# A new order of the opening of a retention/Hyena layer on eight cores: filter norms, first contractions and sums of squares

## The chip, the cores and the metric

One Trainium2 chip, all 8 cores, one launch. Each core runs the same program on its own slab of tokens and exchanges nothing with the others. The metric is the device time of the slowest core in microseconds (us); lower is better. All spans and starts below are of the slowest core of the profiled execution, core 1, counted from its first instruction.

## The reference, cut to what matters

A diffusion backbone layer. The part that the change touches is the adaLN-modulated RMSNorm, the first projection of its result into the Hyena branch with its short convolution, and the implicit filters of the long convolution with their L1 norm:

```
h = rmsnorm(x, norm1) * (1 + scale1) + shift1          # scale1, shift1 = columns of silu(c) @ w_ada + b_ada
hu = h @ w_in[:, 2048:3584]; u = short_conv3(hu, conv_w, conv_b)
# filters, for two orders, forward and backward lags
z = [t, cos(bands*ang), -sin(bands*ang)]
f = sin(freq * (z @ w1 + b1)); f = sin(freq * (f @ w2 + b2)); f = (f @ w3) * exp(-t*|deltas|)
k = concat(fwd, 0, flip(bwd[1:])); k = k / sum(|k|, axis=lags)
y = irfft(rfft(u) * rfft(k)) + u * bias
```

After it come retention, the gates, the output projection and a SwiGLU FFN with a final RMSNorm; the change leaves them as they are, but for one table load in the FFN's last norm.

## The kernel before

Tokens stand in three sets of 512 columns: a, b and c. A single list, `ORDER` (made by `stage_order`), is written out by hand. Each entry is a stage, such as `("eo", i, o)`, and each of the five engines has a function for those stages in which it takes part; an engine runs its functions in the order of the list, one after the other, and waits where a function has a `wait_ge`. So an entry that waits holds up all later entries of its engine, whatever they need.

The opening runs through these stages:

- `z`: the two sine layers. TensorE multiplies, VectorE reduces the argument (three instructions), ScalarE takes the sine.
- `win i`: ScalarE writes the decay window of block i (`WINB`, two buffers). There are 10 blocks of 128 lags (`LAGS`): 2 for the prompt filters "c", 8 for the long ones "s".
- `eo i,o`: for block i and order o TensorE makes two 128x512 tiles in PSUM, and VectorE multiplies each with the window into `EO` (L1177).
- `mx i,o` and `norm i,o`: ScalarE takes the absolute value of both tiles (L901), VectorE their maximum, which with even and odd parts is half the sum of two absolute lags (L1185), and TensorE adds up over lags with a column of ones (L461).
- `sums f,o`: ScalarE copies the row of sums (L908), TensorE turns it into columns by 8 small products (L468), VectorE inverts and scales (L1191 to L1196), and GpSimd makes the bias row and its two bfloat16 halves (L1549 to L1553; the step "lo").
- `decay`: small tables of the retention decays, with ScalarE and VectorE in turn (L882 to L886, L1163 to L1170).
- `sq`, `ss`, `rms`: squares of x, their sum over the features by a matrix of ones (float32 products, L513), and the inverse root by ScalarE (L936, L939). For sets a and b GpSimd squares (L1578) and TensorE adds all eight tiles; for set c ScalarE squares (L930), GpSimd adds into `NAC` (L1570) and TensorE makes one product.
- `ada i`, `mod1`: columns of the modulation; `hx`: x times scale column times inverse root, by VectorE (L1250); `h`: plus shift, to bfloat16, by ScalarE (L951).
- `hu t,ch`: the projection, 12 chunks for each set, 8 products each (L531); `cv`: the short convolution (L554 to L556); `kd o,f,b`: the spectra of the filters, 16 products and 2 narrow ones for "s" (L500 to L504), evicted by ScalarE (L919) and combined by VectorE; `trp`, `trm`: folded transposes; `fwd`, `prod`: the forward transform of the signal and its product with the spectra (L600, L1273 to L1281); `inv1`: the inverse (L615).

In this kernel the whole filter part with its norms, `sums` and `kd "c"` stands ahead of the first `hu`. The chunk loop then has in each turn a pair `hu a`, `hu b`, one `kd "s"` (order 0 in turns 0 to 3, order 1 in turns 4 to 7), `cv`, `trp`/`trm`, and in turns 8 to 11 two `fwd` and a `prod`. The loads are issued at the start: x of set a from SyncE's queue, x of set b once the first of four w_ada pieces has landed, and from GpSimd's queue the third filter layer (`PWE`), w_ada 0 to 3 and the three thirds of the projection's weights (`WHU`).

## Time and profile before

| | |
|---|---|
| median of 3 runs | 999.73 us (997.18 to 1012.05) |
| the profiled execution | 997.72 us |
| its slowest core's span | 996.0 us (the eight: 982.4 to 996.0) |
| TensorE, VectorE, ScalarE, GpSimd busy | 91%, 46%, 37%, 16% of the span |
| first product of `hu` | 105.7 us |

The time outside the span is 1.7 us. A TensorE product of 512 columns starts 0.22 us after the one ahead of it at full clock and 0.43 us at half; the shown duration (0.38 and more) is that of one product through a pipeline. "PEclk" is the granted clock as a share of full speed.

### The profile page before, as it was taken

To read this page: it belongs to the slowest core of one execution; us is meant where nothing else is said; L and a number is where in the kernel's file an instruction comes from. 1 tells how busy PE (TensorE), PEld (TensorE's weight loads), DVE (VectorE), ACT (ScalarE), POOL (GpSimd) and SP (SyncE) were. 2 spreads that over 40 slices of the span, in tenths; PEclk is the share of its full clock that TensorE was granted. 3 is DMA by queue.
4 is the path that set the end of the run, shared out by engine and by line. 5 is a ranking of instruction groups with operands and counts; after the bars stand their busy time and mean duration, and the time that the engine had idled before them with its cause. 6 is when DMAs were issued, how large, how long until landed. Compare 5 with 4: busy or idle time off the path is not lost.

```text
span 996.0 us, 14588 instructions; the slowest of 8 cores (982.4 to 996.0 us)
## 1 busy us (share of the span) xinstructions
PE 902.8 (91%) x4750; PEld 423.1 (42%) x4750; DVE 461.2 (46%) x868; ACT 373.2 (37%) x644; POOL 156.6 (16%) x262
## 2 busy tenths in 40 slices
PE   3486999999968899979987999999999999999994
PEld 1133344544533455445433444444444444444442
DVE  4778535455325816746557654531122222323224
ACT  1645455553752336456246453431113111131111
POOL 4245463322426010100000100200000000000000
PEclk9987799999999999999989999999999999999998
DMA  9991511307869692392313099999220002100022
GB/s 167 203 177 27 171 64 43 117 1 85 101 81 131 97 123 43 88 162 48 128 63 107 14 201 194 196 158 162 53 60 1 32 32 71 36 12 32 32 84 95
DMA packets 76913, 91.98 MB, mean 92 GB/s; under 512 B 3016, under 2 KB 54920, under 8 KB 76586
## 3 DMA queue, kind: packets, MB, share of 16 engines
q0 software_dynamic: 50032, 45.88, 33.8%
q1 hardware_dynamic: 26810, 45.18, 14.4%
q8 instruction: 41, 0.67, 0.3%
q14 instruction: 30, 0.25, 0.1%
HBM read 121.19 MB, written 15.73 MB: 137 GB/s over the span
## 4 chain that ended last, share of the span: by engine, by line
PE 79%; DVE 9%; DMA 5%; issue 3%; ACT 3%; POOL 0%; DVEq 0%; SPq 0%; ACTq 0%; POOLq 0%
PE ps L837 23%; PE ps L848 11%; PE ps L791 7%; PE ps L531 6%; PE ps L678 5%; PE ps L818 4%; PE ps L500 3%; PE ps L807 3%; PE ps L600 3%; DMA arena<-w_ho 2%; PE ps L671 2%; PE ps L615 1%; PE ps L513 1%; DMA arena<-w_ada 1%; PE ps L628 1%
## 5 line engine op out<-in xcount | busy, mean ns | idle before, releaser
L837 PE MATMUL ps<-arena 128*128 128x512 bf16 x1056 | 228.9, 379 | 0.0
L837 PEld LDWEIGHTS ps<-arena 128*128 128x128 bf16 x1056 | 103.3, 98 | 125.7 <-issue 1.7
L1505 DVE TENSOR_TENSOR arena<-ps,arena 128x512 bf16<-128x512 f32 x66 | 45.6, 692 | 165.0 <-PE ps L837 165.0
L848 PE MATMUL ps<-arena 128*128 128x512 bf16 x528 | 114.4, 379 | 0.0
L1122 ACT ACTIVATE arena<-ps 128x512 f32<-128x512 f32 x66 | 39.3, 595 | 146.8 <-PE ps L837 146.5
L791 PE MATMUL ps<-arena 128*128 128x512 bf16 x384 | 92.1, 396 | 2.2 <-ACT arena L1104 2.2
L1111 ACT ACTIVATE arena<-arena 128x512 f32<-128x512 f32 x48 | 30.2, 630 | 142.7 <-DVE arena L1481 123.7
L1481 DVE SCALAR_TENSOR_TENSOR arena<-ps,sm,arena 128x512 f32<-128x512 f32 x48 | 36.0, 751 | 98.6 <-PE ps L848 82.5
L848 PEld LDWEIGHTS ps<-arena 128*128 128x128 bf16 x528 | 51.7, 98 | 62.2
L678 PE MATMUL ps<-arena 128*128 128x512 bf16 x288 | 68.4, 385 | 1.6 <-DVE arena L1313 1.6
L531 PE MATMUL ps<-arena 128*128 128x512 bf16 x288 | 68.1, 388 | 1.7 <-DVE sm L1201 1.7
L791 PEld LDWEIGHTS ps<-arena 128*128 128x128 bf16 x384 | 38.3, 101 | 49.6 <-issue 10.1
L1454 DVE SCALAR_TENSOR_TENSOR arena<-arena,ps 128x512 f32<-128x512 f32 x48 | 32.0, 684 | 39.3 <-PE ps L807 30.8
L807 PE MATMUL ps<-arena 128*128 128x512 bf16 x192 | 45.4, 379 | 0.8 <-DMA arena<-w_ho 0.8
L1104 ACT ACTIVATE arena<-ps 128x512 f32<-128x512 f32 x48 | 28.0, 594 | 43.3 <-PE ps L791 36.3
L531 PEld LDWEIGHTS ps<-arena 128*128 128x128 bf16 x288 | 28.2, 100 | 34.9 <-issue 5.4
L818 PE MATMUL ps<-arena 128*128 128x512 bf16 x192 | 42.2, 379 | 0.5 <-DVE arena L1461 0.5
L1679 POOL DMA_DIRECT2D arena<-w_f x12 | 10.5, 902 | 193.0 <-DVE arena L1481 143.6
L678 PEld LDWEIGHTS ps<-arena 128*128 128x128 bf16 x288 | 27.4, 99 | 31.1 <-issue 4.0
L984 ACT ACTIVATE arena<-ps,sm 128x512 bf16<-128x512 f32 x36 | 25.8, 745 | 26.6 <-PE ps L556 20.3
L1051 ACT CAST arena<-ps 128x512 bf16<-128x512 f32 x36 | 20.9, 585 | 39.5 <-PE ps L678 27.6
L500 PE MATMUL ps<-arena 128*128 128x512 bf16 x136 | 34.4, 394 | 0.7 <-DVE sm L1191 0.7
(224 smaller groups left out, 1251.0 us busy)
## 6 DMA issues: line engine op xcount, KB each, us to landing
arena<-w_in POOLq DMA_DIRECT2D x11, 1024.0 KB, 19.7
arena<-w_f POOLq DMA_DIRECT2D x10, 1024.0 KB, 32.2
arena<-w_ada POOLq DMA_DIRECT2D x16, 512.0 KB, 9.8
arena<-xT SPq DMA_DIRECT2D x3, 2048.0 KB, 19.6
arena<-xT SPq DMA_DIRECT2D x24, 256.0 KB, 5.2
x1s<-arena SPq DMA_DIRECT2D x24, 256.0 KB, 7.3
arena<-x1s SPq DMA_DIRECT2D x24, 256.0 KB, 2.7
yT<-arena SPq DMA_DIRECT2D x24, 256.0 KB, 2.0
```

What stands on the lines that cost most here:

```text
L500: ins = pe.matmul(ps, lhsT=tab[:, q, n, :], rhs=EO[o][2 * i + q // 2], start=n == 0, stop=n == nT - 1 and q != 0)
L531: ins = pe.matmul(ps, lhsT=WHU[:, k, ch * 128:(ch + 1) * 128], rhs=HT[t][:, k, :], start=k == 0, stop=k == 7)
L678: ins = pe.matmul(ps, lhsT=w[:, k, h * 128:(h + 1) * 128], rhs=HT[t][:, k, :], start=k == 0, stop=k == 7)
L791: ins = pe.matmul(ps, lhsT=w[oc // 4][:, k, oc % 4 * 128:(oc % 4 + 1) * 128], rhs=HT[t][:, k, :], start=k == 0, stop=k == 7)
L807: ins = pe.matmul(ps, lhsT=w[:, k, oc * 128:(oc + 1) * 128], rhs=src[:, k, :], start=k == 0, stop=k == 3)
L818: ins = pe.matmul(ps, lhsT=WO[:, k, oc * 128:(oc + 1) * 128], rhs=MIXT[:, k, :], start=k == 0, stop=k == 7)
L837: ins = pe.matmul(ps, lhsT=w[cb][:, k, c:c + 128], rhs=HT[t][:, k, :], start=k == 0, stop=k == 7)
L848: ins = pe.matmul(ps, lhsT=WF2[k][:, oc * 128:(oc + 1) * 128], rhs=UT[:, k, :], start=k == 0, stop=k == 21)
L1122: act.activation(out=SA[ch % 2], in_=B["fa", t, ch], func=AF.Silu).then_inc(A.sem, 1); A("fa", t, ch)
L1454: v.scalar_tensor_tensor(out=tg, in0=tg, scalar=1.0, in1=B["y", t, oc, i], op0=ALU.add, op1=ALU.mult).then_inc(V.sem, 1); V("m", t, oc, i)
L1481: v.scalar_tensor_tensor(out=out, in0=B[stage, t, oc], scalar=g, in1=old, op0=ALU.mult, op1=ALU.add).then_inc(V.sem, 1); V(what, t, oc)
L1505: v.tensor_tensor(out=UT[:, ch, :], in0=B["fb", t, ch], in1=SA[ch % 2], op=ALU.mult).then_inc(V.sem, 1); V("ut", t, ch)
```

## The change

It moves stages of the opening and gives some of them to other engines; the list after the chunk loop stays.

- The first two windows stand ahead of `z`, the last third of the second sine layer after the first filter block's first half. `PWO` (the third layer with the sign of the second half) is made before `z`, not after it.
- In the block loop of 10 turns nothing of the norm is left. In it stand now: squares of a (ScalarE) and their sum (GpSimd, `NAC`) in turns 0 and 1, `decay` in turn 3, the norm of a, `ada 0,1` and `mod1` in turn 4, `hx a` in 5 and 6, `ada 2,3` and `h a` in 7, squares of b (ScalarE) with their sum over tiles by TensorE in 8 and 9, and `hu a,0` in 8. Then `rms b`, `hu a,1`, `hx b` and `h b` in turn, `hu b,0` and `hu b,1`.
- The maxima are taken after that, in turns 0 and 1 of the chunk loop, of tile pairs at once: for order 0 VectorE clears the sign bit of 1024 columns and takes the maximum, for order 1 ScalarE takes the absolute value (also 1024 columns). All 20 results are kept (`MX`), and `norm` and `sums` follow in turns 1 and 2. The bias row of `sums` is made by VectorE in place of GpSimd. `kd "c"` comes in turn 3, `kd "s"` in turns 3 to 10, `fwd` in 9 to 12.
- `hx` multiplies by the inverse root alone; `h` applies scale and shift, both as columns. The transforms of set c's norm stand one turn later.
- A table load of ScalarE stands ahead of the first square of the last norm, not behind the last.

```
 def stage_order():
-    o = [("z", 1, 0), ("z", 1, 1), ("z", 2, 0), ("z", 1, 2), ("z", 2, 1), ("z", 2, 2), ("decay",), ("win", 0), ("win", 1)]
-    o += [("sq", "a", k) for k in range(4)]
...
+    o = [("win", 0), ("win", 1), ("z", 1, 0), ("z", 1, 1), ("z", 2, 0), ("z", 1, 2), ("z", 2, 1), ("mask",)]
+    for i in range(10):
+        o.append(("eo", i, 0))
+        if i == 0:
+            o.append(("z", 2, 2))
+        o.append(("eo", i, 1))
         if i < 8:
             o.append(("win", i + 2))
+        if i < 2:
+            o += [("sq", "a", k) for k in range(4 * i, 4 * i + 4)]
+        if i == 3:
+            o += [("decay",)]
         if i == 4:
+            o += [("rms", "a"), ("ada", 0), ("ada", 1), ("mod1",)]
+        if i in (5, 6):
+            o += [("hx", "a", k) for k in range(4 * i - 20, 4 * i - 16)]
+        if i == 7:
+            o += [("ada", 2), ("ada", 3)] + [("h", "a", k) for k in range(8)]
         if i in (8, 9):
             for k in range(4 * i - 32, 4 * i - 28):
+                o += [("sq", "b", k), ("ss", "b", k)]
+        if i == 8:
+            o += [("hu", "a", 0)]
+    o += [("rms", "b"), ("hu", "a", 1)] + [("diag", ch) for ch in range(2)]
     for k in range(8):
+        o += [("hx", "b", k), ("h", "b", k)]
+    o += [("hu", "b", 0), ("hu", "b", 1)]
+    terms = [(f, n) for f, n in LAGS]
+    side = {0: [("mx", f, o, n) for f, n in terms[:5] for o in range(2)],
+            1: [("norm", f, o, n) for f, n in terms[:2] for o in range(2)] + [("sums", "c", 0), ("sums", "c", 1)] + [("norm", f, o, n) for f, n in terms[2:4] for o in range(2)] + [("mx", f, o, n) for f, n in terms[5:] for o in range(2)],
+            2: [("norm", f, o, n) for f, n in terms[4:] for o in range(2)] + [("sums", "s", 0), ("sums", "s", 1)] + [("sq", "c", k) for k in range(4)],
+            3: [("kd", 0, "c", 0), ("kd", 1, "c", 0)] + [("sq", "c", k) for k in range(4, 8)], 4: [("rms", "c")],
+            5: [("hx", "c", k) for k in range(4)], 6: [("hx", "c", k) for k in range(4, 8)],
+            7: [("h", "c", k) for k in range(4)], 8: [("h", "c", k) for k in range(4, 8)]}
     for ch in range(15):
+        if 1 < ch < 12:
+            o += [("hu", "a", ch), ("hu", "b", ch)]
         if ch < 12:
-            o += [("hu", "a", ch), ("hu", "b", ch), ("halo", ch)]
+            o.append(("halo", ch))
         if ch < 10:
             o.append(("diag", ch + 2))
-        if ch < 4:
-            o.append(("kd", 0, "s", ch))
+        if ch == 3:
+            o += side.pop(3)
+        if 3 <= ch < 7:
+            o.append(("kd", 0, "s", ch - 3))
...
-        if 8 <= ch < 12:
-            o += [("fwd", 0, 2 * ch - 16), ("fwd", 0, 2 * ch - 15), ("prod", 0, ch - 8)]
+        if 9 <= ch < 13:
+            o += [("fwd", 0, 2 * ch - 18), ("fwd", 0, 2 * ch - 17), ("prod", 0, ch - 9)]
         o += side.get(ch, [])
...
     def scalar_program(act):
         def z(layer, b):
+            table("silu_and_others")
...
         def win(i):
+            table("natural_log_exp_and_others")
...
+        def mx(f, o, n):
+            if o == 0:
+                return
+            m = LAGS.index((f, n))
+            if m == 0:
+                act.wait_ge(P.sem, P["rms", "b"])
+            if m >= 2:
+                act.wait_ge(V.sem, V[("mx", LAGS[m - 2][0], 1, LAGS[m - 2][1])])
+            act.activation(out=ABE[o][m % 2], in_=R[:, 69120 + 1024 * m:70144 + 1024 * m], func=AF.Abs).then_inc(A.sem, 1); A("abs", m)
...
-            act.activation(out=HT[t][:, k, :], in_=XT[t][:, k, :], func=AF.Identity, bias=colm[:, k, GROUP[t]:GROUP[t] + 1], scale=1.0).then_inc(A.sem, 1); A("h", t, k)
+            act.activation(out=HT[t][:, k, :], in_=XT[t][:, k, :], func=AF.Identity, bias=colm[:, k, g:g + 1], scale=A1[:, k, g:g + 1]).then_inc(A.sem, 1); A("h", t, k)
...
         def square(name, t, x, oc):
             act.wait_ge(V.sem, V[name, t, oc])
+            if name == "x2" and oc == 0:
+                table("natural_log_exp_and_others")
...
     def vector_program(v):
+        def mx(f, o, n):
+            m = LAGS.index((f, n))
+            if m == 0 and o == 0:
+                v.wait_ge(A.sem, A["h", "b", 7])
+            ab = ABE[o][m % 2]
+            if o == 0:
...
+                v.tensor_scalar(out=ab.bitcast(mybir.dt.uint16), in0=R[:, 46592 + 1024 * m:47616 + 1024 * m].bitcast(mybir.dt.uint16), scalar1=0x7FFF, scalar2=None, op0=ALU.bitwise_and).then_inc(V.sem, 1); V("abs", m)
+                v.wait_ge(V.sem, V["abs", m])
+            else:
+                v.wait_ge(A.sem, A["abs", m])
+            v.tensor_tensor(out=MX[f, o, n], in0=ab[:, 0:512], in1=ab[:, 512:1024], op=ALU.max).then_inc(V.sem, 1); V("mx", f, o, n)
...
         def sums(f, o):
...
+            v.tensor_tensor(out=b, in0=SROW[o][0:1, :], in1=HYB[0:1, o * 512:(o + 1) * 512], op=ALU.mult).then_inc(V.sem, 1); V("bsr", f, o)
+            v.wait_ge(V.sem, V["bsr", f, o])
+            v.tensor_copy(out=hi, in_=b).then_inc(V.sem, 1); V("hi", f, o)
+            v.wait_ge(V.sem, V["hi", f, o])
+            v.tensor_tensor(out=lo, in0=b, in1=hi, op=ALU.subtract).then_inc(V.sem, 1); V("lo", f, o)
...
-            v.scalar_tensor_tensor(out=x, in0=x, scalar=A1[:, k, GROUP[t]:GROUP[t] + 1], in1=NRS[t], op0=ALU.mult, op1=ALU.mult).then_inc(V.sem, 1); V("hx", t, k)
+            v.tensor_tensor(out=x, in0=x, in1=NRS[t], op=ALU.mult).then_inc(V.sem, 1); V("hx", t, k)
...
+        v.wait_ge(L_pw3.sem, L_pw3["all"])
+        v.tensor_scalar(out=PWO.rearrange("p a b -> p (a b)"), in0=PWE.rearrange("p a b -> p (a b)"), scalar1=sgn, scalar2=None, op0=ALU.mult).then_inc(V.sem, 1); V("pwo")
```

The PSUM banks of the first chunks are chosen by a new function, `early`: banks 0 to 5 in chunks 0 to 2, with 6 and 7 for the first two `hu a` and then the norms; later all eight.

## Rows read from the trace of the kernel before

**Rows 1.** The page: busy time of each engine, share of the span, instructions.

```profile
PE 902.8 (91%) x4750; PEld 423.1 (42%) x4750; DVE 461.2 (46%) x868; ACT 373.2 (37%) x644; POOL 156.6 (16%) x262
```

**Rows 2.** One stretch: length, busy time of each engine, clock, DMA share, GB/s.

```profile
88.00:105.30 17.30, 10.57 (x92) 6.15 (x91) 11.54 (x20) 10.78 (x19) 5.99 (x6) 0.55 0.38 123
```

**Rows 3.** Landings: third filter layer, windows' row, w_ada, `WHU`.

```profile
L1557 POOL DMA_DIRECT2D arena<-pw x2: 557/558/560, 2.3 to 3.3; - x2
...
DMA to landing us min/median/max: 3.8/6.8/9.8
...
arena<-dlt SPq DMA_DIRECT2D x1, 256.0 KB, 9.7
...
L1559 POOL DMA_DIRECT2D arena<-w_ada x2: 944/948/952, 5.6 to 6.4; - x2
...
DMA to landing us min/median/max: 41.7/44.4/47.2
...
L1658 POOL DMA_DIRECT2D arena<-w_in x3: 961/972/980, 7.3 to 9.0; - x3
...
DMA to landing us min/median/max: 53.1/59.4/68.1
```

**Rows 4.** Order of time, sine layers to the first filter block: start, us, what.

```profile
10.67 0.80 DVE L1144 TENSOR_SCALAR arena<-ps,sm 64x512 f32<-64x512 f32 x1 [6.80 <-PE ps L440]
...
25.95 0.49 DVE L1159 TENSOR_SCALAR arena<-arena,sm 128x1024 bf16<-128x1024 bf16 x1 [0.39 <-ACT arena L877]
...
27.89 4.03 POOL L1578 TENSOR_TENSOR arena<-arena 128x512 f32<-128x512 f32 x4 [15.13 <-DMA arena<-xT]
28.08 3.88 DVE L1166 TENSOR_SCALAR sm<-sm 128x4 f32<-128x4 f32 x4
...
33.12 4.87 DVE L1177 TENSOR_TENSOR arena<-ps,arena 128x512 bf16<-128x512 f32 x8 [0.37 <-ACT arena L893]
```

**Rows 5.** Order of time: norm of the prompt filters, and later blocks.

```profile
47.34 3.54 PE L468 MATMUL ps<-arena 1*128 1x1 f32 x16 [5.00 <-ACT arena L908]
...
50.81 6.00 PE L513 MATMUL ps<-arena 128*128 128x512 f32 x8
...
62.16 2.48 DVE L1177 TENSOR_TENSOR arena<-ps,arena 128x512 bf16<-128x512 f32 x4 [0.25 <-PE ps L452]
...
68.42 0.75 DVE L1185 TENSOR_TENSOR arena<-arena 128x512 bf16<-128x512 bf16 x2
```

**Rows 6.** Groups by line, 0 to 107 us: busy, mean ns, idle before.

```profile
L866 ACT ACT_TABLE_LOAD x2 | 2.6, 1283 | 1.1 <-PEq L246 1.1
...
L1549 POOL TENSOR_TENSOR arena<-arena 1x512 f32<-1x512 f32 x4 | 5.0, 1254 | 25.8 <-ACT arena L908 25.8
```

**Rows 7.** Order of time: `hx b` and `h a`, then the first chunks.

```profile
90.10 5.39 DVE L1250 SCALAR_TENSOR_TENSOR arena<-arena,sm 128x512 f32<-128x512 f32 x8
90.19 5.01 ACT L951 ACTIVATE arena<-arena,sm 128x512 bf16<-128x512 f32 x8 [1.89 <-DVE sm L1201]
...
105.72 5.79 PE L531 MATMUL ps<-arena 128*128 128x512 bf16 x16
...
115.43 3.62 PE L531 MATMUL ps<-arena 128*128 128x512 bf16 x16
118.89 2.75 PE L500 MATMUL ps<-arena 128*128 128x512 bf16 x12
...
122.98 3.62 PE L531 MATMUL ps<-arena 128*128 128x512 bf16 x16
```

**Rows 8.** Groups by line, 110 to 150 us: the nearest forms of `h` and of `NAC`.

```profile
L984 ACT ACTIVATE arena<-ps,sm 128x512 bf16<-128x512 f32 x4 | 2.7, 687 | 4.3 <-PE ps L556 4.3
...
L1570 POOL TENSOR_TENSOR arena<-arena 128x512 f32<-128x512 f32 x6 | 7.6, 1266 | 3.4 <-ACT arena L930 2.8
```

**Rows 9.** Order of time, TensorE at the end of the chunk loop.

```profile
222.47 3.61 PE L615 MATMUL ps<-arena 128*128 128x512 bf16 x16 [0.94 <-DVE arena L1281]
```

**Rows 10.** Order of time, ScalarE in the last norm.

```profile
986.18 0.69 ACT L936 ACTIVATE arena<-ps,sm 128x512 f32<-128x512 f32 x1 [0.90 <-PE ps L825]
```

More of the change, by code:

```diff
@@ L152, in stage_order @@
-        if i == 9:
-            o += [("rms", "b")]
-    o += [("diag", ch) for ch in range(2)] + [("ada", 2), ("ada", 3)]
+                o += [("sq", "b", k), ("ss", "b", k)]
+        if i == 8:
+            o += [("hu", "a", 0)]
+    o += [("rms", "b"), ("hu", "a", 1)] + [("diag", ch) for ch in range(2)]
     for k in range(8):
-        o += [("h", "a", k), ("hx", "b", k)]
-    o += [("sums", "s", 0), ("sums", "s", 1)]
-    o += [("kd", 0, "c", 0)] + [("h", "b", k) for k in range(8)] + [("kd", 1, "c", 0)]
@@ L1659, in gpsimd_program @@
         pool.memset(UALL, 0.0).then_inc(G.sem, 1); G("blank")
-        pool.wait_ge(L_hyb.sem, L_hyb["all"])
-        stages = dict(sums=sums, sq=sq, diag=diag, halo=halo, halo_c=halo_c, edge=edge, inv2=inv2, tables=tables, load=load)
+        stages = dict(sq=sq, diag=diag, halo=halo, halo_c=halo_c, edge=edge, inv2=inv2, tables=tables, load=load)
         for stage, *args in ORDER:
```

177 lines of the change are left out of this document (68 added, 109 removed).

## The prediction

> **What bounds the kernel now.** I read the page first: TensorE is busy 902.8 of 996.0 us, no other engine above 46% [rows 1], so the span is TensorE's work plus the time in which it has nothing. The view of stretches says where that is: of the 17.3 us before 105.3, TensorE is busy 10.6, at a granted clock of 0.55 [rows 2]. The order of time shows the cause. The opening is a string of steps that wait for each other: sine layers from 10.67, `decay` in which VectorE needs 3.88 us for four tiny instructions while GpSimd squares, first filter block on VectorE only at 33.12 [rows 4], and the first `hu` at 105.72. From there each turn repeats without a hole: a pair `hu a`, `hu b` from 115.43 to 118.89 (3.46 us, 16 products of 0.216), one `kd "s"` to 122.98 (4.09) [rows 7]. So the change is worth what it does to the point at which TensorE becomes dense, corrected for work moved across it. I call the mark M: before, `hu` 0 to 3, `kd "s"` 0 to 3 and `cv` 0 are done at 105.72 + 5.79 + 3 x 3.46 + 4 x 4.09 + 1.3 = 139.6 (`cv`: six products of 0.216). Nothing behind M changes its order but for one step at the end of the loop.
>
> **The walk through the changed opening**, with the times of this execution.
>
> *Sine layers.* `PWO` now stands ahead of VectorE's first `z` and waits for the third filter layer, which lands at 3.3 + 9.8 = 13.1 [rows 3]. With its 0.49 us [rows 4] the first `z` starts at 13.7 in place of 10.67; about 1 us comes back, because an instruction there had waited beside a GpSimd memset. So all sine steps are 2.0 late. Two table loads of 1.28 [rows 6] are added on ScalarE: the windows' row lands at 3.0 + 9.7 = 12.7 [rows 3], two windows take 1.4, and the load ends at 15.4, ahead of the first sine at 15.9. Cost nothing by 0.5 us. "ScalarE: Activation LUTs" of the Trainium skill (What ACT_TABLE_LOAD costs) counts 2.66 us for a switch; the next instruction here follows a load of 1.28 without a gap, so the trace doesn't agree; by the page the sines would be another 0.9 us late and the sum 1003, inside the forecast.
>
> *First blocks.* `decay` no longer stands ahead, `z 2,2` stands inside: block 0 is through at 30.5, before at 33.12 + 2.48 = 35.6. A block costs VectorE 2.48 [rows 5]. Blocks 1 to 3 end at 37.9; ScalarE's windows and squares of a (8 of about 0.6, as `h` [rows 7]) keep pace. Then `decay`: VectorE waits for ScalarE until 40.0 and runs its small instructions beside GpSimd's additions, which run until 42.6 (7 of about 1.3, [rows 8]). By the row of four at 0.97 beside squares [rows 4] it is through at 45.0, so it costs 7.0; without contention four of 0.97 shrink to about 0.2, 3 us less. This removes none of the old price, it only moves it.
>
> *Blocks 4 to 9.* Block 4 to 47.5, `ada` and `mod1` 0.8, blocks 5 to 7 7.4, eight `hx a` of 0.67 [rows 7] 5.4 (only the two-operand form is unseen), `ada 2,3` 0.4: 61.5. w_ada 3 has landed at 53.6 [rows 3]. `h a` now has two columns: 0.63 before [rows 7], 0.69 in the nearest form with two [rows 8], I take 0.72 with the gap: done at 67.7. ScalarE goes on with four squares of b to 70.1. TensorE was idle, so four `ss b` run at half clock, 6.0 per four [rows 5]: 74.2. `hu a,0` follows to 76.1; its weights land at 60.4 [rows 3]. Behind that ScalarE evicts `hu a,0` and only then squares the other four tiles: 79.2; last `ss b` 80.8; root 82.2. `hx b` takes 5.4 to 87.6, the last `h b` ends at 88.4, `hu b,0` at 88.7, `hu b,1` at 90.5 at full clock (at half, 1.7 more). VectorE evicts it to 91.2 (0.7).
>
> *The maxima.* Here the wait comes that replaces the removed ones. VectorE starts the 20 maxima behind that eviction. The bit clear over 1024 columns I take as `PWO`'s 0.49 [rows 4], a maximum as 0.375 [rows 5]: with the waits between, 1.45 for a pair of orders. Five pairs and 1 us for GpSimd's `halo` and `diag`: 99.4. `sums "c"`: TensorE 1.77 each [rows 5], VectorE 2.9 each (bias row 0.7, cast 0.4, difference 0.7, the rest small; GpSimd takes 1.25 for the first [rows 6], so at most 1.2 more): 105.3. Five more pairs: 112.7. TensorE meanwhile does `hu` pair 2 and `cv` 0, and then stands before the last norms. Row copied 113.9, `sums "s"` 3.54 [rows 5]: 117.5. Pair 3 with a low clock as at 105.72, 5.6 [rows 7]: 123.1. `kd "c"` 3.0 (twelve products and their waits, an estimate), `kd "s"` 0 4.1: 130.2. Three `kd "s"` of 4.09 are left: M at 142.5, against 139.6, **2.9 us later**.
>
> *Behind M.* `fwd` stands a turn later, so one `cv` pair less (1.3 us) covers the last product, for which TensorE already waits 0.94 [rows 9]: 1.3 later. The transform tables and `rc` are asked for three turns later; by the turns left there are 20 us for them. The table load moved in the last norm saves nothing: TensorE is what ScalarE waits for there [rows 10]; the additional loads after sets a and b lie beside idle time of ScalarE, busy 37% [rows 1]; uncovered they would cost 1.28 each, which I don't count.
>
> Sum: 997.7 + 2.9 + 1.3 = 1001.9. The profiled execution lies 2 us under the median and within the shown runs, so I take 1002 for the median too, without more.
>
> **Bounds.** Faster: `ss b` at full clock 2.2, `h` as before 0.8, `decay` without contention 3.0, pair 3 at full clock 2.0, a little on the bit clear 0.6: 8.6, so 993. Slower: bit clear unable to run at `PWO`'s pace. The nearest row of one column per cycle is `hx` at 0.67 for 512 float32, 1.2 for 1024: 0.71 x 10 = 7.1; one-row instructions as on GpSimd 2.4; `hu b,1` at half clock 1.7; more contention 2: 1015.
>
> **Rivals.** (1) *The head start survives.* At 88.7 TensorE has `hu b,1` 1.7, 20 norms 4.4, four `sums` 7.1, pairs 2 and 3 6.9, `cv` 1.3, `kd "c"` 3, four `kd "s"` 16.4 ahead, 40.8 us. Without a stall M is at 129.5, 10.1 earlier, and with the 1.3 at the end the time 989. For it: all this work exists and VectorE is only 46% busy. Against it: the list puts the norms ahead of the third pair, and the maxima can't start before `h b`. It would need the maxima and `sums` (21.5 us of VectorE) to take under 12. (2) *Slower: the bit clear.* An integer operation on the reinterpreted tiles may not have the fast form of a bfloat16 multiply: 1.2 each, all ten on the path, 1009. It decides from 0.6 upward, since VectorE is the late one. "VectorE: DVE Perf Modes" of the Trainium skill (The perf-mode tier table) gives 4x to a one-input instruction on 16 bits in SBUF; `PWO`'s 0.49 agrees; by it the result is the forecast, which is why this rival has no more than its chance. (3) *The loads.* The spectra tables are asked for behind `ada 1`, now at 47, and share the engines with `WHU`. The thirds of `WHU`, 1 MB each, land 7 and 10 us apart [rows 3]; 1 MB more puts the first third from 60.4 to 70 at the latest, against a need at 74.2. If it landed at 80, the time would be 1008. (4) *It does only half of what it says:* `hu a,0` ahead of the last block holds up ScalarE's squares, counted above; taken alone some 3 us of the loss.
>
> **How the numbers follow.** The forecast, M within -8 and +8 of before, has 0.55; rival 1 0.2, rival 2 0.15, rival 3 0.03, the rest is something not seen. The range 989 to 1012 leaves out half of rival 1 and the far end of rival 2. 2% is 20 us, about what a measurement of this kernel can tell from no change, and the whole idle time that the change could win is half of that: within 2% 0.97, faster 0.01, slower 0.02.
>
> **What would show it.** VectorE's first `z` near 13.7; block 0 done near 30.5; `decay` some 7 us on VectorE; `h a` near 62 to 68; first product of `hu` near 74, of `hu b` near 82 to 89; VectorE in one unbroken run of maxima and `sums` from 91 to 113 with TensorE waiting for it at the norms; bit clear 0.49; M near 142.5. The prediction is wrong if TensorE is dense from 90, if the bit clear takes above 0.6, or if a load is what is waited for.

## The result: 4.2 us slower, and the profile after

After the change the kernel takes 1002.71 us (median of 20 runs), before it 999.44 (20 runs, alternating on the same chip): ratio 1.0042, 95% interval 1.0032 to 1.0053. The ratio leaves out the executions in which a die ran at a lower clock, and by it the change costs 4.2 us; the two medians, which hold them, lie 3.3 apart. That is inside 2%, and small, but the interval leaves out 1. The forecast was 1002.

The page of the profiled execution after (span 999.7 us, core 0 the slowest; busy time of each engine, share of the span, instructions):

```profile
PE 903.3 (90%) x4736; PEld 419.8 (42%) x4736; DVE 464.5 (46%) x890; ACT 379.8 (38%) x636; POOL 139.0 (14%) x241
```

TensorE is busy 0.5 us more than in [rows 1], in nearly the same number of instructions. The view of stretches, core 0 (length, busy time of TensorE, its weight load, VectorE, ScalarE and GpSimd, granted clock, DMA share, GB/s; the first row answers to [rows 2]):

```profile
88.00:105.30 17.30, 12.59 (x43) 6.07 (x42) 12.50 (x34) 6.73 (x8) 9.21 (x17) 0.65 0.00 0
```

```profile
60.00:72.00 12.00, 7.16 (x15) 3.07 (x16) 1.07 (x2) 6.25 (x10) 0.00 (x0) 0.61 1.11 170
72.00:90.00 18.00, 14.20 (x39) 4.55 (x36) 8.14 (x14) 12.21 (x18) 2.54 (x8) 0.81 0.32 98
90.00:101.00 11.00, 6.45 (x24) 4.13 (x24) 8.66 (x24) 6.01 (x7) 7.21 (x11) 0.65 0.00 0
101.00:113.00 12.00, 11.29 (x54) 5.29 (x53) 8.98 (x25) 6.92 (x10) 2.93 (x9) 0.90 0.00 1
113.00:125.00 12.00, 12.00 (x45) 4.24 (x44) 11.38 (x18) 4.92 (x9) 9.16 (x14) 0.86 0.30 94
```

The first `hu` now runs at 70.58, 35 us before that of [rows 7] (31 in the means below). But from 60 to 72, when little but ScalarE has work, and from 90 to 101, when VectorE does the maxima, TensorE stands for some 40% of the time, and the clock granted to it is nearer to the half than to the full in both (0.61, 0.65; the half is 0.5). It is dense and near full clock only from 101 on.

**Where the 4 us lie.** The last convolution of sets a and b has the same work behind it in both kernels, and the inverse transform follows it. Start times in us, mean over the eight cores of one profile each:

```
                      first h a  first hu  first max  last cv a/b  first inv1  first k/q projection
before                    87.83    103.36      -          216.60      220.09        314.99
after                     59.84     71.96    92.57        219.80      224.59        319.26
```

So 3.2 us are lost up to the last `cv`, 1.3 between it and `inv1` (4.79 in place of 3.49), and nothing behind. From one core to another the difference at the last `cv` goes from -0.6 to +8.9: the first steps wait for loads that land at other times on each core (the multiplication that makes `PWO` starts between 9.11 and 13.55 after the change). I therefore compare means over eight cores from here on. A mean of one profile has its own spread: runs 3, 4, 6 and 8 below change nothing ahead of the first maximum, and it lies between 92.41 and 92.90 in them, so a few tenths of a microsecond say nothing. The 3.2 are less sure still, as the cores of before lie between 212.5 and 219.0.

Order of time, after, core 0: `decay` (L1178, L1181), the root mean square of a (L527), `ada 0` (L487) and block 5 (L1192).

```profile
35.40 0.63 ACT L942 ACTIVATE arena<-arena 128x512 f32<-128x512 f32 x1 [0.79 <-POOL arena L1590]
...
37.85 0.30 DVE L1178 TENSOR_SCALAR sm<-sm 128x8 f32<-128x8 f32 x1 [1.76 <-ACT sm L891]
38.26 2.70 DVE L1181 TENSOR_SCALAR sm<-sm 128x4 f32<-128x4 f32 x4
...
41.08 2.04 PE L527 MATMUL ps<-arena 128*128 128x512 f32 x2 [4.26 <-POOL arena L1590]
...
42.92 1.89 PE L487 MATMUL ps<-arena 128*128 128x2 bf16 x64
...
45.64 0.69 DVE L1192 TENSOR_TENSOR arena<-ps,arena 128x512 bf16<-128x512 f32 x1
```

`decay` does hold VectorE: block 3 ends at 36.1, block 4 starts at 41.8, 5.7 us. But the row of L527 is the one that counts: at the same time TensorE waits 4.26 us for GpSimd's sum of squares of a, and `ada 0` (L487), whose result VectorE needs, is queued behind that wait. VectorE would have stood anyway; run 1 tests it.

From `h a` to the maxima, same view and core (L967 `h`, L942 squares, L519 `ss b`, L948 root, L1280 `hx b`, L1290 eviction of `hu b`, L1203 bit clear, L1207 maxima, L468 norm products):

```profile
58.45 5.73 ACT L967 ACTIVATE arena<-arena,sm 128x512 bf16<-128x512 f32 x8
...
64.84 5.91 PE L519 MATMUL ps<-arena 128*128 128x512 f32 x8 [5.08 <-ACT arena L942]
70.58 1.89 PE L537 MATMUL ps<-arena 128*128 128x512 bf16 x8
...
72.79 2.48 DVE L1192 TENSOR_TENSOR arena<-ps,arena 128x512 bf16<-128x512 f32 x4 [11.73 <-PE ps L460]
...
73.82 3.67 PE L519 MATMUL ps<-arena 128*128 128x512 f32 x8 [0.49 <-ACT arena L942]
...
77.59 0.69 ACT L948 ACTIVATE arena<-ps,sm 128x512 f32<-128x512 f32 x1 [2.36 <-PE ps L519]
...
79.10 4.90 DVE L1280 TENSOR_TENSOR arena<-arena 128x512 f32<-128x512 f32 x8 [3.83 <-ACT arena L951]
...
83.02 6.82 PE L537 MATMUL ps<-arena 128*128 128x512 bf16 x13 [0.33 <-ACT arena L967]
...
89.94 0.69 DVE L1290 CAST arena<-ps 128x512 bf16<-128x512 f32 x1 [2.65 <-PE ps L537]
...
91.26 0.76 DVE L1207 TENSOR_TENSOR arena<-arena 128x512 bf16<-128x512 bf16 x2
```

Two things are to be seen. VectorE is idle for 11.73 us before block 9, because its products are queued on TensorE behind `ss b` and `hu a,0`. And four `ss b` (x8: the trace has two instructions for each) take 5.91 us after TensorE's 5.08 us of rest, the next four 3.67. `hu b,1` too runs at half clock (most of the 6.82).

The norms and the third pair:

```profile
96.18 3.54 PE L475 MATMUL ps<-arena 1*128 1x1 f32 x16 [2.23 <-ACT arena L908]
...
101.44 4.61 PE L537 MATMUL ps<-arena 128*128 128x512 bf16 x16
...
107.30 2.75 PE L468 MATMUL ps<-arena 128*1 128x512 bf16 x12
...
108.54 0.76 DVE L1207 TENSOR_TENSOR arena<-arena 128x512 bf16<-128x512 bf16 x2
...
110.75 1.91 PE L475 MATMUL ps<-arena 1*128 1x1 f32 x16 [0.70 <-ACT arena L908]
...
114.76 0.95 DVE L1216 TENSOR_SCALAR sm<-sm 128x4 f32<-128x4 f32 x1
...
116.71 1.46 DVE L1227 CAST arena<-arena 1x512 bf16<-1x512 f32 x1
...
128.62 3.61 PE L537 MATMUL ps<-arena 128*128 128x512 bf16 x16 [1.24 <-ACT arena L917]
```

The twelve norm products from 107.30 run through without a wait: TensorE and VectorE's last maximum (108.54 + 0.76) arrive together. That is neither the forecast (TensorE stands there for VectorE) nor rival 1 (TensorE dense from 90).

### The profile page after: what moved, and what is told of

Same layout as the page of the kernel before. It is cut to its first block, busy times and chain, and to the rows that moved or that the text cites. A ratio compares the mean times of both kernels' runs of the same rounds, so it can differ in the third digit from the quotient of the medians.

```text
span 999.7 us, 14479 instructions; the slowest of 8 cores (990.3 to 999.7 us)
## 1 busy us (share of the span) xinstructions
PE 903.3 (90%) x4736; PEld 419.8 (42%) x4736; DVE 464.5 (46%) x890; ACT 379.8 (38%) x636; POOL 139.0 (14%) x241
## 4 chain that ended last, share of the span: by engine, by line
PE 78%; DVE 8%; DMA 5%; issue 4%; ACT 3%; POOL 1%; DVEq 0%; ACTq 0%; POOLq 0%; SPq 0%
PE ps L843 23%; PE ps L854 11%; PE ps L797 7%; PE ps L537 6%; PE ps L684 4%; PE ps L824 4%; PE ps L507 3%; PE ps L813 3%; PE ps L606 3%; DMA arena<-w_ho 2%; PE ps L677 2%; PE ps L621 2%; PE ps L634 1%; DMA arena<-w_ada 1%; PE ps L519 1%
## 5 line engine op out<-in xcount | busy, mean ns | idle before, releaser
L843 PE MATMUL ps<-arena 128*128 128x512 bf16 x1056 | 228.9, 379 | 0.0
L854 PE MATMUL ps<-arena 128*128 128x512 bf16 x528 | 114.5, 379 | 0.0
L797 PE MATMUL ps<-arena 128*128 128x512 bf16 x384 | 91.2, 393 | 1.4 <-ACT arena L1120 1.4
L537 PE MATMUL ps<-arena 128*128 128x512 bf16 x288 | 72.6, 401 | 4.4 <-ACT arena L967 2.7
L684 PE MATMUL ps<-arena 128*128 128x512 bf16 x288 | 66.9, 379 | 1.6 <-DVE arena L1343 1.6
L813 PE MATMUL ps<-arena 128*128 128x512 bf16 x192 | 45.3, 379 | 2.3 <-DMA arena<-w_ho 2.3
L824 PE MATMUL ps<-arena 128*128 128x512 bf16 x192 | 42.2, 379 | 0.8 <-DVE arena L1491 0.8
```

Of the source, the lines that this page charges most:

```text
L537: ins = pe.matmul(ps, lhsT=WHU[:, k, ch * 128:(ch + 1) * 128], rhs=HT[t][:, k, :], start=k == 0, stop=k == 7)
L684: ins = pe.matmul(ps, lhsT=w[:, k, h * 128:(h + 1) * 128], rhs=HT[t][:, k, :], start=k == 0, stop=k == 7)
L797: ins = pe.matmul(ps, lhsT=w[oc // 4][:, k, oc % 4 * 128:(oc % 4 + 1) * 128], rhs=HT[t][:, k, :], start=k == 0, stop=k == 7)
L813: ins = pe.matmul(ps, lhsT=w[:, k, oc * 128:(oc + 1) * 128], rhs=src[:, k, :], start=k == 0, stop=k == 3)
L824: ins = pe.matmul(ps, lhsT=WO[:, k, oc * 128:(oc + 1) * 128], rhs=MIXT[:, k, :], start=k == 0, stop=k == 7)
L843: ins = pe.matmul(ps, lhsT=w[cb][:, k, c:c + 128], rhs=HT[t][:, k, :], start=k == 0, stop=k == 7)
```

## The experiments

Twelve kernels: single edits of the changed kernel, three that combine them (runs 9, 10 and 12), and run 11, an edit of the kernel before. Most of them test the forecast's own theory: VectorE is what is late, with `decay`, the maxima and the sums on the path, and the forward turn comes on top. Where the texts call a theory A, it is that one. Ratios are to the kernel before.

**Run 1 (e1_decay_late). `decay` off the opening.**

```diff
-        if i == 3:
-            o += [("decay",)]
...
+        if ch == 5:
+            o.append(("decay",))
```

> The changed kernel with the stage decay moved from turn 3 of the filter loop to turn 5 of the chunk loop, nothing else. Theory A (the opening is one serial string through VectorE: filter blocks, then h a, squares, hx b, then maxima): VectorE's 4.2 us for decay (37.6 to 41.8 on core 0) leave the string, so the last ab cv of the chunk loop starts about 4 us earlier on the mean of the eight cores than in the changed kernel, and the time falls from 1.004 to about 1.000 of the kernel before. Theory B (ScalarE or a w_ada load sets when h a may start): the mark moves by less than 1 us, time 1.003 to 1.004.

1.0055 (1.0039 to 1.0071); last `cv` at 220.06, after 219.80: nothing gained. The trace of this kernel, core 1, shows why:

```profile
42.52 2.05 PE L527 MATMUL ps<-arena 128*128 128x512 f32 x2 [4.25 <-POOL arena L1590]
...
44.36 1.89 PE L487 MATMUL ps<-arena 128*128 128x2 bf16 x64
...
45.51 0.17 DVE L1234 TENSOR_TENSOR sm<-ps,sm 128x8 f32<-128x8 f32 x1 [4.78 <-PE ps L487]
```

The time of `decay` has become an idle time of VectorE of 4.78 us, behind `ada 0` and so behind the same GpSimd sum. Theory A fell at this place.

**Run 2 (e2_hua_late). `hu a,0` behind the last filter block** (rival 4 of the forecast).

```diff
-        if i == 8:
-            o += [("hu", "a", 0)]
-    o += [("rms", "b"), ("hu", "a", 1)] + [("diag", ch) for ch in range(2)]
+    o += [("rms", "b"), ("hu", "a", 0), ("hu", "a", 1)] + [("diag", ch) for ch in range(2)]
```

> The changed kernel with hu a,0 taken out of turn 8 of the filter loop and put behind the root of b, ahead of hu a,1. Theory A: ScalarE no longer waits for it between the two halves of b's squares, and the last filter block and the last four sums of squares come 2 us earlier; hu a,0 itself falls into TensorE's wait for h b. Mark 2 to 2.5 us earlier, time 1.002. Theory B (the first contraction ahead of the last block is of use because it fills TensorE): the 1.9 us reappear behind, mark unchanged or 2 us later, time 1.004 to 1.006.

1.0054 (1.0039 to 1.0069), last `cv` 218.75, 1.05 earlier, about half of what A expected; the ratio alone would not show it. The squares of b now wait for another thing, the products that free their four buffers (this kernel, core 0; L940 squares, L517 `ss b`):

```profile
66.31 6.58 PE L517 MATMUL ps<-arena 128*128 128x512 f32 x8 [5.08 <-ACT arena L940]
...
70.16 0.63 ACT L940 ACTIVATE arena<-arena 128x512 f32<-128x512 f32 x1 [1.08 <-PE ps L517]
```

**Run 3 (e9_clear_twice). The bit clear twice**, as a price on VectorE: the second instruction writes the same tile again.

```diff
+                v.tensor_scalar(out=ab.bitcast(mybir.dt.uint16), in0=R[:, 46592 + 1024 * m:47616 + 1024 * m].bitcast(mybir.dt.uint16), scalar1=0x7FFF, scalar2=None, op0=ALU.bitwise_and).then_inc(V.sem, 1); V("abs2", m)
+                v.wait_ge(V.sem, V["abs2", m])
+                v.wait_ge(V.sem, V["abs", m])
```

> The changed kernel with each of the ten bit clears of VectorE issued twice (each waits for itself), same result. Theory A (VectorE's run of maxima and sums is what the norms wait for): 10 x (0.42 + 0.1) = 5.2 us later at the mark, time 1.0094 of the kernel before. Theory B (TensorE's own work is the bound in turns 0 to 3): under 1.5 us later, time up to 1.0057.

1.0102 (1.0086 to 1.0118), last `cv` 224.30, 4.5 later. A pair of orders now takes 1.80 us (from the clear at 94.23 to the next at 96.03), 0.6 more than after. For ten pairs that is 6.0, and three quarters of it reach the end.

```profile
94.23 0.42 DVE L1203 TENSOR_SCALAR arena<-arena 128x1024 uint16<-128x1024 uint16 x1
94.75 0.43 DVE L1205 TENSOR_SCALAR arena<-arena 128x1024 uint16<-128x1024 uint16 x1
...
96.03 0.51 DVE L1203 TENSOR_SCALAR arena<-arena 128x1024 uint16<-128x1024 uint16 x1
```

**Run 4 (e4_bias_gpsimd). Bias rows of `sums` on GpSimd**, as before the change.

```diff
-            v.tensor_tensor(out=b, in0=SROW[o][0:1, :], in1=HYB[0:1, o * 512:(o + 1) * 512], op=ALU.mult).then_inc(V.sem, 1); V("bsr", f, o)
...
+            pool.tensor_tensor(out=b, in0=SROW[o][0:1, :], in1=HYB[0:1, o * 512:(o + 1) * 512], op=ALU.mult).then_inc(G.sem, 1); G("bsr", f, o)
...
+            pool.tensor_copy(out=hi, in_=b).then_inc(G.sem, 1); G("hi", f, o)
...
+            pool.tensor_tensor(out=lo, in0=b, in1=hi, op=ALU.subtract).then_inc(G.sem, 1); G("lo", f, o)
```

> The changed kernel with the bias row of sums (product, cast, difference) given back to GpSimd, as in the kernel before. Theory A: two times 1.9 us leave VectorE ahead of the second half of the maxima, mark 3.5 us earlier, time 1.0005. Theory B: GpSimd's instructions, 3.0 us for each row and both with two inputs from SBUF, block the maxima beside them, so that of the 3.8 us only 0 to 1.5 are won, time 1.003 to 1.004.

1.0105 (1.0086 to 1.0125), last `cv` 223.14, 3.3 later: worse than any theory had it. VectorE's last maximum ends at 109.4 on core 0, where it did after (109.3): what left VectorE came back as waits and as longer instructions beside GpSimd's (two maxima 1.94 in place of 0.76). And GpSimd's rows of `sums "s"` held up its additions for set c, ScalarE's squares behind them, and ScalarE's copies for `kd` behind those (this kernel, core 0):

```profile
101.10 1.11 DVE L1218 TENSOR_TENSOR sm<-sm 128x4 f32<-128x4 f32 x1
...
102.65 1.94 DVE L1207 TENSOR_TENSOR arena<-arena 128x512 bf16<-128x512 bf16 x2
...
121.43 1.15 ACT L942 ACTIVATE arena<-arena 128x512 f32<-128x512 f32 x2 [8.58 <-POOL arena L1588]
...
123.73 0.75 DVE L1252 SCALAR_TENSOR_TENSOR arena<-arena,sm,ps 128x512 bf16<-128x512 f32 x1 [5.92 <-ACT arena L917]
```

**Run 5 (e3_mx_first). Four maxima ahead of `hu b,1`.**

```diff
-    o += [("hu", "b", 0), ("hu", "b", 1)]
+    o += [("hu", "b", 0)] + [("mx", f, o, n) for f, n in terms[:2] for o in range(2)] + [("hu", "b", 1)]
...
```

> The changed kernel with the first four maxima put between hu b,0 and hu b,1 in the list, so that VectorE begins them at 87.3 instead of waiting until 89.9 for hu b,1 and evicting it first. Theory A (VectorE's start of the maxima sets TensorE's first norms): sums c start 3 us earlier and so does everything up to the mark, ab cv 3 us earlier than in the changed kernel, time 1.001. Theory B (ScalarE's absolute values or the row copies set it): under 1 us, time 1.0035.

1.0038 (1.0007 to 1.0069), first maximum 3.25 earlier (89.32), last `cv` 2.0 earlier (217.84), of the 3 that A expected. Where the rest goes isn't shown; `hu b,1` now stands behind those four maxima.

**Run 6 (e7_few_maxima). Twelve of the twenty maxima left out** (in stage 1 those of `terms[5:]` go as well; the norm sums then take the first maxima again, so the filters are scaled by another number).

```diff
-            pe.wait_ge(V.sem, V["mx", f, o, n])
+            if n < 2:
+                pe.wait_ge(V.sem, V["mx", f, o, n])
...
-    side = {0: [("mx", f, o, n) for f, n in terms[:5] for o in range(2)],
+    side = {0: [("mx", f, o, n) for f, n in terms[:4] for o in range(2)],
```

> The changed kernel with 8 of the 20 maxima: VectorE and ScalarE make those of the first four blocks only, and each norm product of the long filters takes one of the first two results again, so the norms of the long filters are not the true ones; TensorE's work is unchanged. Theory A (one unbroken string through VectorE to the last norm): 6 pairs of 1.2, 7 us earlier at the mark, time 0.997. Theory C, formed from the changed kernel's trace (VectorE holds TensorE only until sums c; from 99.6 on TensorE is dense by itself and reaches the last norms when VectorE does): only the one pair ahead of sums c counts, 1 to 1.5 us, time 1.003.

1.0055 (1.0041 to 1.0069), last `cv` 218.79: at most 1.0 us for more than 7 us of VectorE's work, and the spans (table behind run 12) do not show even that. Only maxima behind `sums "c"` and one pair ahead of it went, and behind `sums "c"` TensorE has work of its own. Runs 3, 5 and 6 together: the maxima ahead of `sums "c"` are on the path, those behind it are not, but have one or two microseconds of cover and no more: the second clears of run 3 cost 3.0 us ahead of `sums "c"` and 3.0 behind it, and 4.5 of the 6.0 arrived.

**Run 7 (e10_ada_first). `ada 0` and `ada 1` ahead of the root mean square of a**, with `decay` late, since run 1 said what covers it.

```diff
         if i == 4:
-            o += [("rms", "a"), ("ada", 0), ("ada", 1), ("mod1",)]
+            o += [("ada", 0), ("ada", 1), ("mod1",)]
+        if i == 5:
+            o += [("rms", "a")]
```

> Decay moved to turn 5 of the chunk loop as in the run e1_decay_late, and also rms a moved from turn 4 to turn 5 of the filter loop, behind ada 0 and ada 1 on TensorE. Theory D, from that run's trace (TensorE stood at rms a for GpSimd's eight-tile sum, and ada 0, block 5 and all behind it stood behind that, so the sum of squares covered decay): now decay's 4.2 us come free, mark 3 to 4 us earlier than in the changed kernel, limited by the landing of w_ada 3 near 53.6, time about 1.001. If decay's price is lost in another wait still: under 1 us.

1.0029 (1.0017 to 1.0042). First `h a` 2.0 earlier (57.86), first maximum 1.9 (90.69), last `cv` 1.9 (217.91): what is won at `h a` arrives whole. It is about half of what was expected, because the sum of a is waited for once more, at `hx a` (this kernel, core 0, L1282), and block 6 is queued behind that:

```profile
42.76 2.48 DVE L1194 TENSOR_TENSOR arena<-ps,arena 128x512 bf16<-128x512 f32 x4
...
47.46 2.50 DVE L1282 TENSOR_TENSOR arena<-arena 128x512 f32<-128x512 f32 x4 [2.21 <-ACT arena L953]
49.88 2.47 DVE L1194 TENSOR_TENSOR arena<-ps,arena 128x512 bf16<-128x512 f32 x4
```

**Run 8 (e5_fwd_early). The forward turn back at turn 8** of the chunk loop, for which all of `h c` stands in turn 7.

```diff
-            7: [("h", "c", k) for k in range(4)], 8: [("h", "c", k) for k in range(4, 8)]}
+            7: [("h", "c", k) for k in range(8)]}
...
-        if 9 <= ch < 13:
-            o += [("fwd", 0, 2 * ch - 18), ("fwd", 0, 2 * ch - 17), ("prod", 0, ch - 9)]
+        if 8 <= ch < 12:
+            o += [("fwd", 0, 2 * ch - 16), ("fwd", 0, 2 * ch - 15), ("prod", 0, ch - 8)]
```

> The changed kernel with fwd and prod back in turns 8 to 11 of the chunk loop and all of h c in turn 7. Expected from the prediction's term behind the mark: the last ab cv starts where it did in the changed kernel, the first inv1 1.3 us earlier (TensorE's wait for the last product falls from about 2.2 to 0.9), time 1.003. Rival (h c or VectorE is late in turn 8 and fwd waits): no gain or a loss of 1 us.

1.0032 (1.002 to 1.0045). Last `cv` unchanged within the spread (220.11), from it to `inv1` 3.50 us in place of 4.79. TensorE's wait for the last product, after (first) and here (second), core 0; compare [rows 9]:

```profile
223.09 4.13 PE L621 MATMUL ps<-arena 128*128 128x512 bf16 x11 [2.24 <-DVE arena L1311]
```

```profile
223.98 3.40 PE L621 MATMUL ps<-arena 128*128 128x512 bf16 x15 [0.93 <-DVE arena L1311]
```

**Run 9 (e11_four_edits). Runs 2, 5, 7 and 8 together.**

> The changed kernel with four of the single edits together: the last w_ada products and mod1 of the opening ahead of the root mean square of a with decay in turn 5 of the chunk loop, hu a,0 behind the last filter block, two pairs of maxima between hu b,0 and hu b,1, and the forward turn back at turn 8. Measured singly at the start of the last a/b convolution: -1.9, -1.0 and -2.0 us, and 1.3 us behind it for the forward turn. Theory of separate places (each edit shortens another stretch of the chain): they add up, last convolution 5 us earlier (214.9 us in the mean over the cores), first inverse product at 218.4, 6 us earlier than in the changed kernel and 1.7 earlier than before: ratio about 0.998. Theory of one meeting point (VectorE's last maximum and TensorE's norm products meet near 109 us, so that an edit on TensorE's side alone or on VectorE's alone gives only part): at most 2.5 us at the last convolution, 4 with the forward turn: ratio about 1.000. Below nothing is excluded by either.

0.9972 (0.9962 to 0.9982), last `cv` 214.43, `inv1` 217.89: 5.4 and 6.7 us earlier than after. Singly runs 2, 5 and 7 gave 4.9 at the last `cv`, and run 8 another 1.3 behind it: 6.2. They add up; the theory of one meeting point falls.

**Run 10 (e12_hx_between_blocks). `hx a` between the blocks.**

```diff
-        if i in (5, 6):
-            o += [("hx", "a", k) for k in range(4 * i - 20, 4 * i - 16)]
+        if i == 6:
+            o += [("hx", "a", k) for k in range(4)]
         if i == 7:
-            o += [("ada", 2), ("ada", 3)] + [("h", "a", k) for k in range(8)]
+            o += [("ada", 2), ("ada", 3)] + [("hx", "a", k) for k in range(4, 8)] + [("h", "a", k) for k in range(8)]
```

> The kernel e11_four_edits, and in it the scaled inputs of a (hx a) moved: the first four behind block 6, the last four behind block 7 and the w_ada products. In the trace of e10_ada_first VectorE stood 2.2 us (to 47.46) at the first hx a for the root of a, which waits for the squares that GpSimd sums, and block 6 (49.88) was queued behind it. Theory that GpSimd's sum is what covers decay: block 6 starts at about 45.3, the first h a at about 56 in place of 57.9, and the mark of the last convolution is 1 to 2 us earlier than in e11_four_edits, ratio 0.997. Rival, that the landing of w_ada or the blocks themselves are next: h a where it was, no difference to e11_four_edits.

0.9960 (0.9947 to 0.9974), first `h a` 1.7 earlier than in run 9 (56.45, there 58.17), last `cv` 1.8 (212.65). Blocks 5 and 6 now run without a hole, and the next waits show (this kernel, core 0):

```profile
41.24 4.90 DVE L1192 TENSOR_TENSOR arena<-ps,arena 128x512 bf16<-128x512 f32 x8
...
53.52 0.99 PE L487 MATMUL ps<-arena 128*128 128x2 bf16 x32 [3.12 <-DMA arena<-w_ada]
...
54.61 0.17 DVE L1234 TENSOR_TENSOR sm<-ps,sm 128x8 f32<-128x8 f32 x1 [3.60 <-PE ps L487]
...
67.19 2.48 DVE L1192 TENSOR_TENSOR arena<-ps,arena 128x512 bf16<-128x512 f32 x4 [7.61 <-PE ps L460]
...
75.19 5.75 ACT L967 ACTIVATE arena<-arena,sm 128x512 bf16<-128x512 f32 x8
...
82.97 0.76 DVE L1207 TENSOR_TENSOR arena<-arena 128x512 bf16<-128x512 bf16 x2
```

The 3.60 us stand before the addition of w_ada 3, whose product waits for its weights to land: 3.12 us here, 1.0 to 5.0 from core to core. In the changed kernel the trace puts no wait (of 0.2 us or more) of any of the four engines between 14 and 130 us down to a load, on any core. So the loads were not what was lost there; they are what comes next once the queues are shorter. Behind the addition VectorE is idle 7.61 us before block 9, and `h b` starts only at 75.19.

**Run 11 (e8_before_decay_late). The kernel before with `decay` late**, the counterpart of run 1: there it stands between the mask and the first block, with nothing that VectorE would wait for anyway. `win` now asks for the table that `decay` had loaded.

```diff
-    o = [("z", 1, 0), ("z", 1, 1), ("z", 2, 0), ("z", 1, 2), ("z", 2, 1), ("z", 2, 2), ("decay",), ("win", 0), ("win", 1)]
+    o = [("z", 1, 0), ("z", 1, 1), ("z", 2, 0), ("z", 1, 2), ("z", 2, 1), ("z", 2, 2), ("win", 0), ("win", 1)]
...
+        if ch == 5:
+            o.append(("decay",))
...
+            table("natural_log_exp_and_others")
```

> The kernel before with decay alone moved to turn 5 of the chunk loop. In the trace of before it stands between the mask (26.46) and the first block of window products (30.94), with a table load of 1.28 us and two ScalarE steps that VectorE waits for. Theory that decay costs only where nothing covers it: here VectorE and ScalarE stand for it with nothing beside it, so the first block starts about 3.5 us earlier, the norms and everything behind them too, and the first inverse product is 2.5 to 3.5 us earlier: ratio 0.997. Rival: the squares of a, which GpSimd sums from 25.0, or the landing of a weight are next behind it as in the changed kernel: under 1 us, ratio 0.999 to 1.000.

0.9962 (0.9949 to 0.9976). The first block on VectorE starts at 27.99 on core 0 (before, on that core, 30.94), the last `cv` is 2.8 us earlier (213.84), `inv1` too. The same small instructions cost 3 us in one place and nothing in the other (run 1).

**Run 12 (e13_squares_b_first). The squares of b ahead of `h a`**, on top of run 10.

```diff
         if i == 6:
-            o += [("hx", "a", k) for k in range(4)]
+            o += [("hx", "a", k) for k in range(4)] + [("sq", "b", k) for k in range(4)]
         if i == 7:
-            o += [("ada", 2), ("ada", 3)] + [("hx", "a", k) for k in range(4, 8)] + [("h", "a", k) for k in range(8)]
-        if i in (8, 9):
-            for k in range(4 * i - 32, 4 * i - 28):
-                o += [("sq", "b", k), ("ss", "b", k)]
+            o += [("ss", "b", k) for k in range(4)] + [("ada", 2)] + [("hx", "a", k) for k in range(4, 8)]
+            for k in range(4, 8):
+                o += [("sq", "b", k), ("ss", "b", k)]
+            o += [("ada", 3)] + [("h", "a", k) for k in range(8)]
```

> The kernel e12_hx_between_blocks with the squares of b (ScalarE) and their products (TensorE) moved ahead of h a: squares 0 to 3 behind the first four hx a, their products behind block 7, squares and products 4 to 7 ahead of the product of w_ada 3; hx a 4 to 7 ahead of the addition of w_ada 3. In the trace of e12_hx_between_blocks ScalarE had nothing but two single instructions between 46.9 and 54.88, the squares of b stood behind h a (60.53 to 67.6, partly waiting for the half-clock products), block 9's products stood on TensorE behind ss b (VectorE 7.61 us idle to 67.19), root b was done at 72.67, h b began at 75.19 and the first maximum at 82.97. Theory that this order on ScalarE and TensorE is what bounds the opening now: root b behind h a at about 63, h b from about 64, first maximum 8 to 11 us earlier, last convolution 7 to 10 us earlier than in e12_hx_between_blocks (about 204 against 212.65), ratio 0.987 to 0.990. Rival: VectorE, which has blocks 8 and 9, hx b and the maxima, or the landing of w_ada 3 (it held VectorE to 54.61), is next behind it: 2 to 4 us, ratio 0.992 to 0.994. Second rival: the gain of the opening is given back in the chunk loop, where a load or the additions of set c bound it: under 1 us, ratio 0.996.

983.23 us beside 997.04 for before: 0.9861 (0.9841 to 0.9880), 13.8 us faster than before, by the same figures some 18 faster than the changed kernel. Last `cv` 203.49, 9.2 earlier than in run 10. This kernel, core 0:

```profile
46.93 2.17 ACT L942 ACTIVATE arena<-arena 128x512 f32<-128x512 f32 x4
...
47.69 3.67 PE L519 MATMUL ps<-arena 128*128 128x512 f32 x8 [0.96 <-ACT arena L942]
...
57.29 4.87 DVE L1192 TENSOR_TENSOR arena<-ps,arena 128x512 bf16<-128x512 f32 x8
...
65.88 5.75 ACT L967 ACTIVATE arena<-arena,sm 128x512 bf16<-128x512 f32 x8
...
73.67 0.76 DVE L1207 TENSOR_TENSOR arena<-arena 128x512 bf16<-128x512 bf16 x2
```

ScalarE did the squares while it had nothing else, TensorE, not rested, took 3.67 us for each four `ss b` in place of 5.91, blocks 8 and 9 ran in one, and root b stood directly behind `h a`. `h a` itself starts at 58.48, 2.0 later than in run 10, so the gain lies wholly behind it. How much of it is the order and how much the higher clock isn't told apart. So the change's own idea, the earlier opening, works once nothing of set b stands in front of the root of b.

**All runs on one line.** From the first maximum to the last `cv` it is, in the means over eight cores:

```
                first max  last cv  distance            first max  last cv  distance
after               92.57   219.80    127.2   run 3        92.90   224.30    131.4
run 1               92.79   220.06    127.3   run 4        92.41   223.14    130.7
run 2               91.27   218.75    127.5   run 6        92.42   218.79    126.4
run 5               89.32   217.84    128.5   run 9        86.39   214.43    128.0
run 7               90.69   217.91    127.2   run 10       84.78   212.65    127.9
run 8               92.83   220.11    127.3   run 12       75.89   203.49    127.6
```

Where an edit stands ahead of the maxima (runs 1, 2 and 7) the distance stays within 0.3 us, while the first maximum moves by up to 1.9; with the maxima split by `hu b,1` (runs 5, 9, 10 and 12) it is 0.4 to 1.3 longer, while the first maximum moves by up to 16.7. Only what is done to the maxima and `sums` themselves (runs 3, 4 and 6) changes it otherwise. So the first maximum sets the time of all that follows: an edit ahead of it gives at the end what it gives there, and run 1 gives nothing because it doesn't move it.

These marks are of one profile each. The spans themselves, as a mean over the eight cores and over all executions that the ratios use (4 to 17 for each, 6 to 16 for before in each batch; standard errors up to 0.5), are a second reading of the same:

```
before 991.2 to 992.0, after 995.6
run 1  995.2    run 2  994.7    run 3  999.2    run 4  999.4    run 5  993.2    run 6  995.8
run 7  992.5    run 8  993.7    run 9  988.0    run 10 986.4    run 11 988.7    run 12 976.9
```

The change costs 4 us here too, and the runs fall in about the order of their marks, but for run 6: the 1.0 us that its mark gained isn't in its spans. Runs 1, 2 and 6 have ratios above 1.0042, with intervals that overlap that of the change; no single ratio tells them from it.

## Why the prediction was right in its time, and where it was not

Point by point, against the means where the cores differ.

- *What bounds the kernel*, right: the difference arises before TensorE is dense, and nothing is gained or lost behind `inv1`.
- *Sine layers 2.0 late by the third filter layer's landing*: the mechanism is there, the size is that of a core. `PWO` started at 9.11 on core 0 and at 12.6 on core 1 (forecast 13.1); on three cores it fell beside a GpSimd memset (2.8 to 3.0 us for its 0.49). The table loads (1.28, the next instruction without a gap) cost nothing, as taken.
- *`decay` 7.0 us on the path*: **this step failed.** Its size was inside the bounds given (5.7 us on VectorE), but it was put on the path, where it wasn't. The forecast followed VectorE alone and did not ask when `ada 0` could come: it is queued on TensorE behind the root mean square of a, which waits for GpSimd's sum (4.26 us). Without it, run 1 came out 0.3 us later, and run 11, where there never was cover, 2.8 earlier. Run 7, with the cover moved away too, gained 1.9; no run moved `ada 0` and `ada 1` alone, so how much of the 1.9 is `decay`'s isn't measured. That the walk still came to 61.5 for `h a`, near the 59.84 of the mean, is luck: the wait that it had not seen holds `h a` at the same time without `decay` (60.01 in run 1), so charging the stall in its place gave nearly the right time. What the walk was too late by is for the most part the 1.3 us by which `decay` was sized too long (7.0 against 5.7).
- *Squares of b at half clock, and `hu a,0` ahead of the last block* (rival 4): the half clock right (5.91 for four, forecast 6.0), the price of the order not: 3 us were forecast, 1.05 measured (run 2), for the squares then wait for `ss b`. That the squares and `ss b` themselves could stand elsewhere, worth 9 us (run 12), the forecast did not look at.
- *The maxima*: 1.45 us for a pair forecast, 1.20 measured (clear 0.42, two maxima 0.76); ten pairs 2.5 us less. Rival 2 is out: the clear of 1024 columns took 0.42, against 0.49 for the bfloat16 multiplication of the same size. "VectorE: DVE Perf Modes" of the Trainium skill (The perf-mode tier table) gives `tensor_scalar` on bfloat16 in SBUF 4x; the trace agrees, and shows it for this uint16 operation too.
- *VectorE in one unbroken run to 113, TensorE waiting for it at the last norms*: half right. VectorE holds TensorE up to `sums "c"` (it has no products but theirs from 91.8 to 99.6); behind it TensorE has its own work, and both arrive at 109. Run 3 (6.0 us of price, 4.5 paid) puts the slack at one to two microseconds, and run 6 (7 us taken away, at most 1.0 gained) shows that VectorE was not the late one there.
- *`sums "s"` 3.54, M*: 1.91, at the higher clock (0.90 granted from 101 to 113). Against that, `hu b,1` ran at half clock (the 1.7 that stood among the bounds), and the chunk loop opened with a wait of 1.24 for ScalarE's copies, which GpSimd's additions of set c delay. With M carried to the last `cv` as in the execution before (core 1, 79.4 us on) the forecast was 221.9 there, measured 219.8 in the mean and 218.3 on core 0: the walk was 2 to 3.6 us too long (0.6 of it are slips in adding: 61.5 + 8 x 0.72 is 67.3, not 67.7, and 105.3 + 5 x 1.45 is 112.5, not 112.7). But its point of comparison was also too late, the slowest core of before (219.0) in place of the mean (216.6). The difference, 2.9 forecast and 3.2 measured, owes its closeness to these two errors of the same size, and that is luck.
- *The forward turn, 1.3 us*: right in mechanism and size (4.79 against 3.49 us after the change, 3.50 in run 8; TensorE's wait 2.24 against 0.93).
- *Rival 1, the head start survives*: not for this order of stages, for the reason given (the maxima can't start before `h b`). Run 12 shows that it was to be had by another: 983.2, where the rival had 989.
- *Rival 3, the loads*: out for this kernel. Behind 14 us no wait of an engine is put down to a load on any core; that w_ada 3 and `WHU` land in time was right.

What eats the head start is settled by the runs: the string `h a`, squares of b, `ss b`, root b, `h b`, `hu b`, maxima, each waiting for the one before. Shortening it anywhere shortened the time, and taking set b's squares out of it gave 9 us. Open is the size of the loss link by link, since before has a string of other links, and how much of the gain of runs 7 and 12 belongs to each of the things that they moved together; no run changed a load.

## To carry to other kernels

A step that stalls its engine costs nothing if the next step of that engine waits for another chain anyway: before charging a stall, follow the *next* instruction's operands to the engine that makes them, and look for the wait in the queue in front of that. Where an opening is a string of waits across engines, list for each engine what is ready and stands behind something unready; here moving that (squares of b ahead of `h a`) gave 9 us, where starting the projection 31 us earlier had lost 4. When the difference sought is a few microseconds, compare marks averaged over all cores, not the slowest core's times.
